# The second expert product of three token tiles as one pass over the whole table

**Profiler page.** The page is one execution under the profiler, slowest core; times in us unless marked ns, Lnnn a source line. Parts: engine busy times, 40 slices in busy tenths (PEclk is TensorE's granted clock), DMA queues, the critical chain, the costliest instruction groups (busy, mean ns, idle before and its releaser), DMA issues.

```text
span 3830.1 us, 27419 instructions
## 1 busy us (share of the span) xinstructions
PE 2209.0 (58%) x8762; PEld 970.6 (25%) x8762; DVE 1984.7 (52%) x4672; ACT 345.0 (9%) x751; POOL 1959.0 (51%) x2064
## 2 busy tenths in 40 slices
PE   7998005899642468796642468797642333333355
PEld 4546003444410133333310133333310000000011
DVE  2215896443579654534579644434579644444300
ACT  1201000211001011111001001111001000000000
POOL 0001433234566545545666545545666666666665
PEclk9999557999865688898765688898765555555576
DMA  4335666679999989999999989999998999999998
GB/s 153 110 132 189 242 205 254 224 271 339 387 375 332 353 336 376 350 373 389 391 377 335 356 334 378 342 371 391 383 382 329 365 386 381 386 381 385 377 380 343
DMA packets 384430, 1258.49 MB, mean 329 GB/s; under 512 B 34656, under 2 KB 39776, under 8 KB 384288
## 3 DMA queue, kind: packets, MB, share of 16 engines
q0 software_dynamic: 295376, 1075.19, 74.1%
q1 hardware_dynamic: 87760, 177.36, 12.6%
q10 hardware_dynamic: 1152, 4.19, 0.3%
HBM read 1252.42 MB, written 4.19 MB: 328 GB/s over the span
## 4 chain that ended last, share of the span: by engine, by line
PE 40%; DMA 23%; DVE 23%; POOL 7%; issue 7%; ACT 1%; DVEq 0%; POOLq 0%; ACTq 0%; SPq 0%
PE work L467 21%; DMA rows<-in_peer_v,indexT 19%; PE vsum L668 12%; DVE rows L1199 9%; POOL rows L453 7%; DMA rows<-in_peer_u,index_of 4%; PE work L632 3%; PE work L461 1%; DVE vg L874 1%; DVE sel L1161 1%; DVE vg L1157 1%; DVE vg L1149 1%; DVE top_i L872 1%; DVE top_i L878 1%; DVE pick_i L878 1%
## 5 line engine op out<-in xcount | busy, mean ns | idle before, releaser
L1199 DVE CUSTOM_DVE_ANT_0 rows<-rows,hn_now 128x1024 f32<-128x1024 f32 x1024 | 1221.0, 1220 | 835.9 <-DMA rows<-in_peer_u,index_of 805.8
L453 POOL DMA_INDIRECT rows<-in_peer_v,indexT x1024 | 976.5, 954 | 933.8 <-PE vsum L668 663.9
L453 POOL DMA_INDIRECT rows<-in_peer_u,index_of x1024 | 975.5, 953 | 921.5 <-DVEq L1176 370.0
L668 PE MATMUL vsum<-rows,zcoef 128*32 128x512 f32 x4096 | 766.3, 886 | 1144.1 <-DMA rows<-in_peer_v,indexT 1121.4
L467 PE MATMUL work<-wbuf,actT 128*128 128x512 f32 (+1 forms) x1792 | 799.6, 604 | 56.4 <-issue 36.3
L668 PEld LDWEIGHTS vsum<-rows,zcoef 128*32 128x32 f32 x4096 | 152.6, 140 | 1678.7 <-issue 1649.7
L467 PEld LDWEIGHTS work<-wbuf,actT 128*128 128x128 f32 x1792 | 350.7, 200 | 480.6 <-issue 466.1
L632 PE MATMUL work<-actT,wbuf 128*128 128x256 f32 x1024 | 233.7, 387 | 4.8 <-ACTq L803 3.0
L632 PEld LDWEIGHTS work<-actT,wbuf 128*128 128x128 f32 x1024 | 196.2, 194 | 56.4 <-issue 25.4
L461 PE MATMUL work<-const,index_f 128*128 128x128 f32 x8 | 2.8, 449 | 211.1 <-DVEq L1176 211.1
L467 PE MATMUL work<-wbuf,retT_hn 128*128 128x512 f32 x256 | 112.0, 594 | 0.0
(11 more groups left out here) (163 smaller groups left out, 1587.9 us busy)
## 6 DMA issues: line engine op xcount, KB each, us to landing
wbuf<-in_w_in SPq DMA_DIRECT2D x44, 2048.0 KB, 13.1
wbuf<-in_peer_w_query SPq DMA_DIRECT2D x16, 2048.0 KB, 19.2
wbuf<-in_w_ret_branch SPq DMA_DIRECT2D x8, 2048.0 KB, 8.8
wbuf<-in_w_out SPq DMA_DIRECT2D x8, 2048.0 KB, 16.5
rows<-in_peer_u,index_of POOLq DMA_INDIRECT x1024, 6.3
rows<-in_peer_v,indexT POOLq DMA_INDIRECT x1024, 6.3
wbuf<-in_w_att_branch SPq DMA_DIRECT2D x4, 2048.0 KB, 12.7
xh<-in_x SPq DMA_DIRECT2D x8, 512.0 KB, 13.2
```

The lines of the kernel that those rows point to most:

```text
L453: pool.indirect_dma_start(rows[:, n % RING], None, table, bass.IndirectOffsetOnAxis(ap=places, axis=0),).then_inc(row_landed[n % RING], 16)
L668: last = pe.matmul(vsum[half][32 * j:32 * j + 32, :], zcoef[:, j, i % 16], rows[:, n % RING, half * CW:(half + 1) * CW], start=(i == 0), s ...
L1199: dve.tensor_tensor_reduce(out=rows[:, n % RING], in0=rows[:, n % RING], in1=hn_now[:], scale=1.0, scalar=0.0, op0=ALU.mult, op1=ALU.add, ...
```

**Starting point.**

- median of 3 runs: 3836.89 us (3836.52 to 3837.21)
- profiled execution, its own time: 3832.57 us
- its span in the trace: 3830.1 us
- busy: PE, DVE, POOL, ACT: 58%, 52%, 51%, 9%
- mean granted TensorE clock: 0.757
- moved by DMA: 1258.49 MB, mean 329 GB/s

**Task.**

```python
def peer_ffn(hn, w_query, sub_keys_1, sub_keys_2, expert_u, expert_v):
    B, S, D = hn.shape
    T = B * S
    hf = hn.reshape(T, D)
    q = (hf @ w_query).reshape(T, PEER_HEADS, 2, PEER_HALF)
    s1 = jnp.einsum('thc,kc->thk', q[:, :, 0], sub_keys_1, preferred_element_type=F32)
    s2 = jnp.einsum('thc,kc->thk', q[:, :, 1], sub_keys_2, preferred_element_type=F32)
    v1, i1 = lax.top_k(s1, PEER_TOPK)
    v2, i2 = lax.top_k(s2, PEER_TOPK)
    cand_score = (v1[..., :, None] + v2[..., None, :]).reshape(T, PEER_HEADS, PEER_TOPK * PEER_TOPK)
    cand_index = (i1[..., :, None] * N_KEYS + i2[..., None, :]).reshape(T, PEER_HEADS, PEER_TOPK * PEER_TOPK)
    top_score, pick = lax.top_k(cand_score, PEER_TOPK)
    expert_index = jnp.take_along_axis(cand_index, pick, axis=-1)
    gate = jax.nn.softmax(top_score, axis=-1)
    nblk = T // PEER_TOKEN_BLOCK

    def block_fn(args):
        xb, ib, gb = args
        u = expert_u[ib]
        a = jnp.einsum('td,thkd->thk', xb, u, preferred_element_type=F32)
        coef = gb * jax.nn.gelu(a, approximate=False)
        vv = expert_v[ib]
        return jnp.einsum('thk,thkd->td', coef.astype(vv.dtype), vv)

    out = lax.map(block_fn, (hf.reshape(nblk, PEER_TOKEN_BLOCK, D),
                             expert_index.reshape(nblk, PEER_TOKEN_BLOCK, PEER_HEADS, PEER_TOPK),
                             gate.reshape(nblk, PEER_TOKEN_BLOCK, PEER_HEADS, PEER_TOPK)))
    return out.reshape(B, S, D).astype(hn.dtype)
```

**Change tried.** For tiles 3, 4 and 5 the v gathers are gone. For each of their tokens two one-hot matrices are made on VectorE (expert number divided by 128, times the coefficient; expert number modulo 128), and TensorE multiplies them, which gives the token's coefficients over all 16384 experts; ScalarE collects them in `stage_c` and stores them in DRAM, in `c_dram`. After the last front stage the SBUF of the front holds two slabs of table v (8 x 128 rows each), two buffers of coefficients and three tiles of h; the whole of v is read once in 16 slabs, and 768 matmuls of 128 x 512 add all three tiles' second product, interleaved with the last u and v units. h and hn of all tiles are written to DRAM and read back by tile. The v units of tiles 0, 1 and 2 are spread over the u units up to number 224. The core of the diff:

```diff
-FIRST_1 = 25
+FIRST_1 = 23
 EARLY_FROM = 9
-LATE_AHEAD = 18
-LATE_INTO = 8
-XR = 5
+LATE_AHEAD = 20
+LATE_INTO = 12
+
+
+DENSE = (3, 4, 5)
+ROWED = tuple(t for t in range(TILES) if t not in DENSE)
+ND = len(DENSE)
+BG = 8
+NBG = NKEY // BG
+SCAT = P // 4
+DENSE_FROM = 211
...
+    timed = [(a, 0, ("u", a // NU, a % NU)) for a in range(total)]
+    first = [t for t in ROWED if t < 6]
+    count = len(first) * NU
+    for k in range(count):
+        if k < count - 16:
+            tau = NU + LAG + (192 - NU - LAG) * k / (count - 16)
+        else:
+            tau = 192 + 2 * (k - count + 16)
+        timed.append((tau + 0.5, 1, ("v", first[k // NU], k % NU)))
+    for k in range(2 * NU):
+        timed.append((7 * NU + LAG + k + 0.5, 1, ("v", 6 + k // NU, k % NU)))
+    timed.sort()
+    units = [u for _, _, u in timed]
...
+    for t in DENSE:
+        u0 = (t + 1) * NU
+        spread_units([("split", t, 0)] + [("scat", t, i) for i in range(SCAT)], u0 + 2, u0 + (18 if t == DENSE[-1] else NU))
+    p0 = at[("u", DENSE_FROM // NU, DENSE_FROM % NU)]
+    work = []
+    for bg in range(NBG):
+        for d in range(ND):
+            work += [("dense", d, 2 * bg + half) for half in range(2)]
+            if bg == NBG - 1:
+                work.append(("dsum", d, 0))
+                if d:
+                    work.append(("dscale", d - 1, 0))
+    spread(work + [("dscale", ND - 1, 0)], p0, len(units) - 4)
...
+            if i == 16 and tile + 1 < TILES:
+                out.append(("fetch", tile + 1, 0))
...
+            elif i == 20:
+                out.append(("hfetch", tile, 0))
...
+        coefT = sb("coefT", [P, 2, P])
+        hn_in = sb("hn_in", [P, D])
+        h_in = sb("h_in", [P, D])
+        stage_c = sb("stage_c", [P, NBG, 16, BG])
+        one_a = sb("one_a", [P, 4, P])
+        one_b = sb("one_b", [P, 4, P])
+        keys_u = sb("keys_u", [P, 2, P], U32)
+        keys_f = sb("keys_f", [P, 2, P])
...
+        arena = sb("arena", [P, sum(SIZES.values())])
...
+        slab = arena[:, 0:2 * BG * D].rearrange("p (n b d) -> p n b d", n=2, b=BG)
+        coefs_of = arena[:, 2 * BG * D:2 * BG * D + 2 * ND * BG * P].rearrange(
+            "p (n d c) -> p n d c", n=2, d=ND)
+        acc_from = 2 * BG * D + 2 * ND * BG * P
+        acc = arena[:, acc_from:acc_from + ND * D].rearrange("p (d n) -> p d n", d=ND)
...
+            def load_dense():
+                sp.wait_ge(filled, fill_count(GROUPS - 1, LAST_FRONT))
+                sp.wait_ge(dve_made, dve_count(GROUPS - 1, LAST_FRONT, "idxT"))
+                sp.wait_ge(act_made, max(ACT_AT.values()) + 1)
+                for t in range(GT):
+                    sp.wait_ge(stored[t], 32 * GROUPS)
+                for bg in range(NBG):
+                    landed = group_landed[bg % 2]
+                    if bg >= 2:
+                        sp.wait_ge(filled, fill_count(0, ("dense", ND - 1, 2 * (bg - 2) + 1)))
+                    v_src = peer_v.rearrange("(a b) d -> a b d", b=NKEY)[:, bg * BG:(bg + 1) * BG]
+                    sp.dma_start(slab[:, bg % 2], v_src).then_inc(landed, 16)
+                    if bg == 0:
+                        for d, tile in enumerate(DENSE):
+                            sp.dma_start(acc[:, d], h_dram[bass.ds(tile * P, P), :]).then_inc(acc_landed, 16)
+                        sp.wait_ge(c_stored, 16 * (len(SCATS) // 4))
+                    for d in range(ND):
+                        sp.dma_start(coefs_of[:, bg % 2, d].rearrange("p (c n) -> p c n", c=8),
+                                     c_dram[d, :, :, bg * BG * 16:(bg + 1) * BG * 16]).then_inc(landed, 16)
+
             for g in range(GROUPS):
                 loads(g)
+            load_dense()
+            for d, tile in enumerate(DENSE):
+                sp.wait_ge(dense_made, d + 1)
+                sp.dma_start(out[bass.ds(tile * P, P), :], acc[:, d]).then_inc(dense_stored, 16)
+            sp.wait_ge(dense_stored, 16 * ND)
...
+            def scatter(tile, i):
+                stage = ("scat", tile, i)
+                bank, free = bank_of(0, stage)
+                pe.wait_ge(ones_made, SCATS.index((tile, i)) + 1)
+                pe.wait_ge(free, drain_count(0, stage))
+                for j in range(4):
+                    last = pe.matmul(bank[:, j * P:(j + 1) * P], one_a[:, j], one_b[:, j], start=True, stop=True)
+                last.then_inc(filled, 1)
+
+            def dense(d, x):
+                bg, half, stage = x // 2, x % 2, ("dense", d, x)
+                if d == 0 and half == 0:
+                    pe.wait_ge(group_landed[bg % 2], 16 * (1 + ND) * (bg // 2 + 1))
+                bank, free = bank_of(0, stage)
+                pe.wait_ge(free, drain_count(0, stage))
+                by_key = coefs_of[:, bg % 2, d].rearrange("p (t b) -> p t b", b=BG)
+                for b in range(BG):
+                    last = pe.matmul(bank[:, :], by_key[:, :, b], slab[:, bg % 2, b, half * CW:(half + 1) * CW],
+                                     start=(b == 0), stop=(b == BG - 1))
+                last.then_inc(filled, 1)
+
...
+                elif kind == "fetch":
+                    act.wait_ge(stored[a % GT], 32 * (a // GT + 1))
+                    act.wait_ge(hn_loaded, a)
+                    act.dma_start(hn_in[:], hn_dram[bass.ds(a * P, P), :]).then_inc(hn_fetched, 16)
+                elif kind == "hfetch":
+                    n = rowed(a)
+                    act.wait_ge(stored[a % GT], 32 * (a // GT + 1))
+                    if n:
+                        act.wait_ge(out_stored, 16 * n)
+                    act.dma_start(h_in[:], h_dram[bass.ds(a * P, P), :]).then_inc(h_fetched, 16)
+                elif kind == "scat":
+                    if b % 4 == 0 and c_stores_by(a, b):
+                        act.wait_ge(c_stored, c_stores_by(a, b))
+                    drain_to(0, ("scat", a, b), 0,
+                             stage_c[:, :, 4 * (b % 4):4 * (b % 4) + 4].rearrange("p g t b -> p t g b"),
+                             view=lambda bank: bank[:, :].rearrange("p (t g b) -> p t g b", t=4, b=BG))
+                    if b % 4 == 3:
+                        act.dma_start(c_dram[DENSE.index(a), :, b // 4],
+                                      stage_c[:, :, :, :].rearrange("p g t b -> p (g t b)")).then_inc(c_stored, 16)
...
+                    act.dma_start(h_dram[bass.ds(tile * P, P), :], xh[:, t]).then_inc(stored[t], 16)
+                    act.dma_start(hn_dram[bass.ds(tile * P, P), :], hn(tile)).then_inc(stored[t], 16)
...
+                elif kind == "split":
+                    dve.tensor_scalar(keys_u[:, 0], indexT[:, a], 7, None, ALU.logical_shift_right)
+                    dve.tensor_scalar(keys_u[:, 1], indexT[:, a], NKEY - 1, None, ALU.bitwise_and).then_inc(dve_step, 1)
+                    dve.wait_ge(dve_step, next_step())
+                    dve.tensor_copy(keys_f[:], keys_u[:]).then_inc(dve_step, 1)
+                    dve.wait_ge(dve_step, next_step())
+                    dve.wait_ge(coef_turned, a + 1)
+                elif kind == "scat":
+                    n = SCATS.index((a, b))
+                    if n:
+                        dve.wait_ge(filled, fill_count(0, ("scat",) + SCATS[n - 1]))
+                    iota = const[:, C_IOTA:C_IOTA + P]
+                    for j in range(4):
+                        token = 4 * b + j
+                        dve.tensor_scalar(one_a[:, j], iota, keys_f[:, 0, token:token + 1],
+                                          dots[:, a % 2, token:token + 1], ALU.is_equal, ALU.mult)
+                    dve.tensor_tensor(one_b[:], iota.unsqueeze(1).to_broadcast([P, 4, P]),
+                                      keys_f[:, 1, 4 * b:4 * b + 4].unsqueeze(2).to_broadcast([P, 4, P]),
+                                      ALU.is_equal).then_inc(ones_made, 1)
+                elif kind == "dense":
+                    stage = ("dense", a, b)
+                    if b == 0 and a == 0:
+                        dve.wait_ge(acc_landed, 16 * ND)
+                    dve.wait_ge(filled, fill_count(0, stage))
+                    bank, free = bank_of(0, stage)
+                    part_acc = acc[:, a, (b % 2) * CW:(b % 2 + 1) * CW]
+                    dve.tensor_tensor(part_acc, bank[:, :], part_acc, ALU.add).then_inc(dve_step, 1)
+                    dve.wait_ge(dve_step, next_step())
+                    dve.sem_inc(free, 1)
+                    if b == 2 * NBG - 1:
+                        dve.sem_inc(dense_added, 1)
+                elif kind == "dscale":
...
-    nc = _bacc.Bacc("TRN2", target_bir_lowering=False, num_devices=1)
+    nc = _bacc.Bacc("TRN2", target_bir_lowering=False, num_devices=1, dynamic_dma_scratch_size=4096)
...
+    h_dram = nc.dram_tensor("h_dram", (SEQ, D), _mybir.dt.float32, kind="Internal").ap()
+    hn_dram = nc.dram_tensor("hn_dram", (SEQ, D), _mybir.dt.float32, kind="Internal").ap()
```

(92 more changed lines are left out.)

130 lines of the change are left out of this document (68 added, 62 removed).

**Forecast.** The prediction took DMA transfers to bound the kernel where the change acts. From 3837 us it took off 169 us net by bytes and added 55 us for small pieces and VectorE, giving about 3720 us, range 3630 to 3825.

**Effect.** Run time went up by 5.0%.

The changed kernel takes 4027.72 us (median of 4 runs, 4021.93 to 4040.37), against 3837.05 us for the kernel before in the same series: 191 us slower, a ratio of 1.0496 (95% interval 1.0465 to 1.0526). Its profiled execution took 4031.45 us, its span in the trace is 4029.7 us.

A forecast was written before the change was run, and what follows sets the result against it.

The forecast's parts named there:

- The sum by bytes: Whole kernel: 384 gathers removed save 532 us, 133 MB of added loads and stores take 363 us, net 169 us less.
- the small pieces: Coefficients read back in 512 B pieces: 68 us more at half the rate, an estimate, taken as 40 us.
- The middle: Middle stretch: front work, u products and scatter use up most of VectorE's 290 us of slack; 15 us, a guess.
- The dense products: At the end: 768 products at 0.47 us, 360 us in all, fit beside over 900 us of transfers.
- a clock staying near 0.6: At the end: the exception named under which the dense products would not fit beside the transfers.
- The way to a slower kernel: Front's chains hold the middle, 190 us recovered instead of some 420, end receives 250 us: about 3890 us; slower 0.15.
- the 190 us supposed: Slower case: time recovered from the removed gathers, instead of some 420 us, if the front's chains hold the middle.
- the main sum: Whole kernel: 3837 - 169 + 55, about 3720 us, the 55 being small pieces and VectorE in the middle.

**Why the prediction was wrong.**

The prediction was 3720 us, in 3630 to 3825, with 0.82 for faster; the kernel took 4027.7 us, against 3837.1 us before. The main cause of the slowdown is that the change traded transfer time, which it did save, for work on TensorE and VectorE, which go through the kernel's list in order; that work had to fit beside the transfers and did not. The scatter in the middle (one-hot matrices on VectorE, their products on TensorE, drains on ScalarE) costs 168 us: with it left out the kernel takes 3859.2 us. Half of the dense products at the end (the matmuls with slabs of table v) costs 87 us: with it left out, 3941.1 us. With both left out it takes 3760.5 us and is 1.9% faster than before.

- *The sum by bytes: 532 us less for 384 gathers, 363 us more for 133 MB of loads and stores, so 169 us less, of which some 40 are lost to coefficients read in 512 B pieces.* Right in its net, in part by luck. The time of the DMA packets on the three queues, as a share of the span that 16 engines have, fell by 120 us (3332 to 3212 us), where the terms give 129. The loads and stores took 360 us more (12.9% of 3830.1 us before, 21.2% of 4029.7 us after), as summed. But the gathers took only 481 us less, since those that are left moved at 0.371 MB per us (873.84 MB in 58.5% of the span) instead of 0.379; why is open. And the small pieces were priced too high, at 40 us: with 25 MB of them among 273 MB, the queue that carries them moved 0.364 MB per us (272.84 MB in 18.6% of the span) against 0.368 before, a difference of 8 us. The Trainium skill, "DMA: Bandwidth & Descriptors", Specifications, puts the least piece for the full rate at 512 B; by that rule there is no penalty, and the trace agrees to within those 1%.
- *The middle: the scatter uses up most of the 290 us in which VectorE waited for gathered rows, priced at 15 us, a guess.* This is the step that failed most: the scatter cost 168 us. Slack in sum isn't slack at the moment it is needed. The 384 one-hots of 0.355 us (0.283 us of busy time each, pipelined) and 96 of 0.69 us are 175 us of VectorE's time, and they come partly where it is fullest: from 2700 to 3000 us, where the last group's top-16 search stands, it was 254 of 300 us busy, and the DMA share was 0.71. And each of the 96 steps ties TensorE to VectorE, which the sum did not count at all: TensorE stood 448 us at them, and GpSimd, which may not reuse a row buffer until its reader (VectorE for u, TensorE for v) is through, stopped gathering meanwhile. With the one-hots made nearly free the kernel took 3932.7 us, with the waits gone but the work kept 3931.0 us: either one taken away gives about 95 us, both with the rest of the scatter 168 us, so they overlap. What TensorE's products and ScalarE's drains cost by themselves is not shown.
- *The dense products: 768 at 0.47 us, 360 us, which fit under the transfers.* The price of an instruction was nearly right (689.4 us for 1536, 0.449 us each), the count was half of it. A float32 matmul of the program stands as two MATMUL instructions in the profile; the kernel before shows it, with 4096 instructions for 256 units of 8 matmuls. The right term was 690 us, beside the v units of the end, and TensorE was busy 281 of 300 us there (3300 to 3600 us). The condition that the prediction named, a clock staying near 0.6, did not arise: the granted clock was 0.95 to 0.98, near the 2.4 GHz level, and TensorE was a limit all the same.
- *The way to a slower kernel: the middle held by the front's chains and not by transfers, so that the missing gathers give little back, 3890 us, at 0.15.* Its outcome came true, its cause only in part. Little was given back: at its first dense product (3102.5 us) the changed kernel was 18.5 u rows ahead of the one before, some 60 us instead of the 190 us supposed, and had 49 MB more still to move. But from 2100 to 3000 us it was the scatter that held the transfers and not the front: without the scatter the DMA share there is 0.94 to 0.95 instead of 0.71 to 0.88. The front's chains can account only for what is missing earlier. The price was too low for two more reasons: it took the dense products as free, and its sum, 3837 - 190 + 250, leaves out the 55 us that the main sum counts for small pieces and VectorE.
- *The rest.* From the 3760 us with both left out to 3720 us there are 40 us, and more is hidden by an end at 389 GB/s. The larger loss is ahead of the scatter: from 900 to 1800 us the DMA share is 0.89 against 0.96 before, which is some 60 us, and by 1975 us the changed kernel had moved 533 MB against 577 MB, 44 MB or some 120 us at 362 GB/s. The sum by bytes holds only if the transfers go on at the old rate there. From 900 to 1800 us GpSimd waits 142 us for VectorE to free a u row, against 31 us before, while u rows go ahead faster (about 306 against 264). That the engines' chains bind there once v gathers are fewer is argued from these numbers and not tested, so the cause of this part stays open. The smaller descriptor scratch of the changed kernel is an unlikely cause: put alone into the kernel before it gave a ratio of 1.0006.

**What to carry to other kernels.**

Before work is moved from a saturated resource to engines with "slack", add it up in the stretch and at the spot in each in-order list where it will stand, and count every place where one engine must meet another, above all if either holds buffers that feed the saturated resource. Count instructions in the profile against those of the program before pricing new ones by a mean: here one float32 matmul was two instructions, and the error was 330 us of engine time. A stage that is cheap in bytes at the end of a kernel is only cheap if its own engine has the room, so price both, and expect at least the larger: here the end, from the first dense product on, had some 860 us of bytes (324 MB at the old end's 377 GB/s) and 836 busy us of TensorE, and it took 927 us.

**What the runs showed of the hardware.**

- A DMA share near 1 is not the ceiling of the rate. The changed kernel moved 371 GB/s at a share of 0.99 (3300 to 3600 us), the kernel with half of the dense products 393 GB/s at 1.03 in the same stretch, and the one that also leaves out the scatter 389 GB/s over its last 850 us. The Trainium skill, "DMA: Bandwidth & Descriptors", Specifications, names about 358 GB/s as the HBM limit of a core, and under Measured it calls this the share of a core when both cores of an HBM domain stream. Here one core ran, and the trace agrees that it may go above: 393 GB/s.
- Weights read with a stride of 8 elements (the dense products' coefficients) had weight loads of 315 ns instead of the front's 200 ns, and the matmuls kept the pace of 0.449 us of busy time an instruction (689.4 us for 1536, and 976.2 us for 2176 of the front's with contiguous weights).
- The granted clock was higher where TensorE was busier: 0.61 over the last 730 us of the kernel before (281 us busy), 0.95, near the 2.4 GHz level, over the last 930 us of the changed kernel (836 us busy).
